# Two layers of a hybrid decoder on one core: constant tables in seven pieces, the input's mean squares ahead of the small projection, three tiles opening the output projection, values of two head pairs in two banks

### What is the reference?

```python
hn = rmsnorm(h, g_mix_pre)                       # x * rsqrt(mean(x*x) + eps) * g
u = hn @ w_in                                    # q, k, v of four mixers, gates, 4 x 1024 merge logits
y = stick_breaking(...), gla(...), mlstm(...), retention(...)   # each: masked scores P, then P @ V
merged = sum(sigmoid(logits[n] + b[n]) * (y[n] @ w_branch[n]) for n in range(4))
h = h + rmsnorm(merged @ w_out, g_mix_post)
h = h + rmsnorm((silu(f @ w_gate) * (f @ w_up)) @ w_down, g_ffn_post)   # f = rmsnorm(h, g_ffn_pre)
```

### What does the change do?

Four things change. The constants are reordered into a first part (the same 257 words) and seven pieces in the order of first use, each loaded by ACT at its own step, and each user waits for its piece alone (`wait_table`; ACT itself waits for the piece two before, since two semaphores alternate). In layer 0 `mean_square_first` runs ahead of `small_first`. The output projection opens with three tiles, the wait on `branch_free` moves ahead of the third tile, DVE makes the `lo` of the third tile's half ahead of its last products, and ACT rounds each half ahead of taking the tile, the last one ahead of the last square. `values` puts the two pairs of a mixer into banks 7 and 4; the meta tokens' matmuls of both pairs are issued with the first pair, each over 64 rows of the array, and so the separate tiles `v0b` and `v0c` and their memsets go.

```diff
+PIECES = [[("ident", 128), ("mean", 128), ("eps", 1)],
+          [("cos", T), ("sin", T)],
+          [("negtri", 128), ("negones", 128), ("negtri0", 32), ("mask_lt", SCW), ("mask_lt0", T)],
+          [("neg_lt", SCW), ("neg_lt0", T)],
+          [("mask_le", SCW), ("mask_le0", T)],
+          [("neg_le", SCW), ("neg_le0", T), ("denind", 32)],
+          [("decay", 4 * SCW), ("decay0", T)],
+          [("headsum", 3 * 32), ("headbc", 6 * P)]]
+PIECE_AT = [0, *itertools.accumulate(sum(w for _, w in piece) for piece in PIECES)]
+ROTATION, KEEP, STICK, GATED, KEYED, DECAYED, NORMED = range(1, len(PIECES))
...
-PROJECT = [("first",), ("group", "mqk1"), ("gate",), ("load_tables", 0), ("silu_tables",),
-           ("group", "gr"), ("load_tables", 1), ("group", "rg"), ("load_tables", 2), ("group", "gqk"),
...
+PROJECT = [("first",), ("group", "mqk1"), ("gate",), ("silu_tables",),
+           ("group", "gr"), ("group", "rg"), ("group", "gqk"),
+           ("conv", 0), ("group", "rq"), ("conv", 1), ("group", "rk"), ("load_tables", ROTATION),
+           ("conv", 2), ("group", "mv"), ("load_tables", KEEP), ("conv", 3), ("group", "gv"), ("load_tables", STICK), ...
+           ... ("group", "sbq"), ("load_tables", GATED), ("turn", "rv"), ("group", "sbk"), ("exp_tables",),
...
+    1: [("load_tables", KEYED), ("gla_soft",), ("sb_mask", 2), ("sb_p", 2)],
+    6: [("load_tables", DECAYED), ("gla_p", 2), ("gla_p", 3), ("ml_em",)],
+    9: [("load_tables", NORMED), ("ml_mask", 1), ("ml_w", 1), ("ml_p", 1)],
...
+OUT_FIRST = 3
+OUT_ORDER = [(n, k) for n in range(OUT_FIRST) for k in range(KT - 2)] + [(n, k) for k in (KT - 2, KT - 1) for n in range(OUT_FIRST)]
...
+        value_banks = [banks[:, n, 0:T] for n in (7, 4)]
+        def wait_table(eng, n):
+            eng.wait_ge(table_loaded[n % 2], 16 * (n // 2 + 1))
...
                 if l == 0:
+                    mean_square_first()
                     small_first(t)
-                    mean_square_first()
...
             def values(l, mix, pair):
+                heads, dst = (2 * pair, 2 * pair + 1), value_banks[pair]
                 for h in heads:
                     wait_p(l, mix, h)
-                mm(ops[:, 0:T], meta_values(mix, pair), M["pt0"][:], start=True, stop=False)
+                if pair == 0:
+                    if mix:
+                        pe.wait_ge(o_free[l], 2 * mix)
+                    else:
+                        pe.wait_ge(ex_free[l], HEADS)
...
+                    for n, rows in enumerate((slice(0, HD), slice(HD, P))):
+                        mm(value_banks[n], M["v0"][rows, mix, :], M["pt0"][rows, :], start=True, stop=False)
                 for h in heads:
-                    mm(ops[head_rows[h], KB1:T], ...)
+                    mm(dst[head_rows[h], KB1:T], ...)
...
             def output(l):                                  # TensorE
-                together([(t, g, 0), (t + 1, g, 1)], OUT_ORDER, ...)
-                pe.wait_ge(branch_free[l], 2 * KT)
-                for m in range(2, KT):
+                together([(t + m, g + m // 2, m % 2) for m in range(OUT_FIRST)], OUT_ORDER, ...,
+                         after={2: lambda: pe.wait_ge(branch_free[l], 2 * KT)})
+                for m in range(OUT_FIRST, KT):
...
             def load_tables(l, n):                          # ScalarE
                 if l == 0:
+                    if n >= 2:
+                        wait_table(act, n - 2)
+                    c = slice(*PIECE_AT[n:n + 2])
+                    act.dma_start(const[:, c], consts[:, c]).then_inc(table_loaded[n % 2], 16)
...
             def output(l):                                  # ScalarE
                 for m in range(KT - 1):
-                    if m:
-                        round_half(2 * G_OUT[l] + m - 1 + ROUND_AHEAD)
+                    if m < KT - 2:
+                        round_half(2 * G_OUT[l] + m + ROUND_AHEAD)
                     take_sublayer(l, 1, t + m, m, q0)
+                round_half(2 * G_OUT[l] + KT - 2 + ROUND_AHEAD)
                 square_sublayer(l, 1, t + KT - 1, KT - 1, q0)
-                round_half(2 * G_OUT[l] + KT - 2 + ROUND_AHEAD)
...
             def branch(l, m):                               # VectorE
+                if m == KT - 1:
+                    rest_of_half(at + REST_AHEAD)
                 for pair in range(2):
...
-                rest_of_half(at + REST_AHEAD)
+                if m < KT - 1:
+                    rest_of_half(at + REST_AHEAD)
```

More of the change, by code:

```diff
@@ L83 @@
 NROWS, FULL_ROW = 11, 5
[L86 to L91, removed]
+PIECES = [[("ident", 128), ("mean", 128), ("eps", 1)],
[6 more added lines that the diff above has]
+          [("headsum", 3 * 32), ("headbc", 6 * P)]]
+CONSTS = [entry for piece in PIECES for entry in piece]
 CONST_W = sum(w for _, w in CONSTS)
+PIECE_AT = [0, *itertools.accumulate(sum(w for _, w in piece) for piece in PIECES)]
+ROTATION, KEEP, STICK, GATED, KEYED, DECAYED, NORMED = range(1, len(PIECES))
 def head_row(pair, i):
@@ L715, in features, with together @@
                 close_tile(last, t)
-            def together(tiles, order, mh, ml, q0, high_ready, low_ready, beside=None):
+            def together(tiles, order, mh, ml, q0, high_ready, low_ready, beside=None, after={}):
                 open_at, seen = {}, -1
@@ L726, in together @@
                     if k == 0:
+                        if n in after:
+                            after[n]()
                         open_at[n] = use_half(g, c), open_tile(t)
@@ L947, in values @@
             def values(l, mix, pair):
[L949 to L954, removed]
+                heads, dst = (2 * pair, 2 * pair + 1), value_banks[pair]
                 for h in heads:
                     wait_p(l, mix, h)
-                mm(ops[:, 0:T], meta_values(mix, pair), M["pt0"][:], start=True, stop=False)
+                if pair == 0:
[3 more added lines that the diff above has]
+                        pe.wait_ge(ex_free[l], HEADS)
+                    name = [k for k, m in V_OF.items() if m == mix][0]
+                    pe.wait_ge(turn_free[l], 2 * TURNS.index(name) + 2)
+                    for n, rows in enumerate((slice(0, HD), slice(HD, P))):
+                        mm(value_banks[n], M["v0"][rows, mix, :], M["pt0"][rows, :], start=True, stop=False)
                 for h in heads:
-                    mm(ops[head_rows[h], KB1:T], M["v"][:, 0, mix, h * HD:h * HD + HD], M["pt"][:, h, 0:256], start=False, stop=False)
+                    mm(dst[head_rows[h], KB1:T], M["v"][:, 0, mix, h * HD:h * HD + HD], M["pt"][:, h, 0:256], start=False, stop=False)
                 for h in heads:
-                    last = mm(ops[head_rows[h], KB2:T], M["v"][:, 1, mix, h * HD:h * HD + HD], M["pt"][:, h, 256:SCW], start=False, stop=True)
+                    last = mm(dst[head_rows[h], KB2:T], M["v"][:, 1, mix, h * HD:h * HD + HD], M["pt"][:, h, 256:SCW], start=False, stop=True)
                 last.then_inc(o_ready[l], 1)
@@ L992, in headbc @@
             def headbc(l):
+                wait_table(pe, NORMED)
                 pe.wait_ge(hrstd_ready, l + 1)
@@ L1033, in output @@
                 q0, g, t = q_start(l), G_OUT[l], TILE[l]["out"]
-                together([(t, g, 0), (t + 1, g, 1)], OUT_ORDER, gathered_h, gathered_l, q0,
-                         lambda k: pe.wait_ge(mh_ready[l], k + 1), lambda k: pe.wait_ge(ml_ready[l], k + 1))
-                pe.wait_ge(branch_free[l], 2 * KT)
-                for m in range(2, KT):
+                together([(t + m, g + m // 2, m % 2) for m in range(OUT_FIRST)], OUT_ORDER, gathered_h, gathered_l, q0,
+                         lambda k: pe.wait_ge(mh_ready[l], k + 1), lambda k: pe.wait_ge(ml_ready[l], k + 1),
+                         after={2: lambda: pe.wait_ge(branch_free[l], 2 * KT)})
+                for m in range(OUT_FIRST, KT):
                     features(t + m, g + m // 2, m % 2, gathered_h, gathered_l, q0)
@@ L1346, in take_out @@
                 act.wait_ge(o_ready[l], n + 1)
-                fn(M["osb"][:, n, :], ops[:, 0:T], ACT.Copy).then_inc(o_free[l], 1)
+                fn(M["osb"][:, n, :], value_banks[n % 2], ACT.Copy).then_inc(o_free[l], 1)
             def sb_soft0(l):
@@ L1634, in scale @@
                 def scale(k):
+                    if n == 1 and k == KT - 1:
+                        wait_taken(dve, TILE[l]["out"] + k)
                     tt(sub[:, k, q0:], sub[:, k, q0:], rstd[:, q0:], ALU.mult).then_inc(post_scaled[l], 1)
@@ L1797, in sb_mask0 @@
             def sb_mask0(l):
+                wait_table(dve, STICK)
                 dve.wait_ge(e0_ready[l], 1)
```

41 lines of the change are left out of this document (21 added, 20 removed).

### Where does the old version spend its time?

How to read it: one execution, slowest core, us unless ns; L and a number is a source line. 1 busy time by engine, 2 the same in 40 slices (tenths; PEclk the granted TensorE clock), 3 DMA queues, 4 the chain that set the end, 5 groups by cost and what they waited for, 6 DMA issues and landing times.

```text
span 969.3 us, 18939 instructions
## 1 busy us (share of the span) xinstructions
PE 952.8 (98%) x7398; PEld 901.3 (93%) x7398; DVE 601.9 (62%) x928; ACT 515.4 (53%) x825; POOL 78.3 (8%) x72
## 2 busy tenths in 40 slices
PE   8989999999999999999999999999999999999998
PEld 6989888899998999999989999888999899999886
DVE  6757566357856655563458785664678566565543
ACT  6534754475456544454456446644755665444542
POOL 1000000000031222220100000000000322122000
PEclk9999999999999999999999999999999999999999
DMA  7855444346552655555544654454465546656652
GB/s 207 286 177 170 131 131 149 110 132 164 173 183 79 214 174 172 175 164 187 172 131 151 186 168 149 131 156 135 131 174 175 174 131 186 197 180 196 216 177 85
DMA packets 164987, 159.42 MB, mean 164 GB/s; under 512 B 9771, under 2 KB 157726, under 8 KB 164542
## 3 DMA queue, kind: packets, MB, share of 16 engines
q1 hardware_dynamic: 163806, 155.17, 51.9%
q10 hardware_dynamic: 928, 3.33, 0.9%
q0 software_dynamic: 192, 0.07, 0.0%
HBM read 156.37 MB, written 1.06 MB: 162 GB/s over the span
## 4 chain that ended last, share of the span: by engine, by line
PE 93%; DVE 4%; DMA 2%; issue 1%; ACT 1%; SPq 0%; DVEq 0%
PE banks L701 25%; PE banks L703 25%; PE banks L702 24%; PE banks L1092 2%; PE banks L1094 2%; PE banks L1093 2%; DMA raw<-in_w_in 2%; PE banks L736 1%; PE banks L751 1%; PE banks L733 1%; PE banks L732 1%; DVE lo L1589 1%; PE banks L959 1%; PE banks L957 1%; DVE term L1909 1%
## 5 line engine op out<-in xcount | busy, mean ns | idle before, releaser
L1589 DVE TENSOR_TENSOR lo<-raw,hi 128x1024 fp32r<-128x1024 f32 (+1 forms) x287 | 347.8, 1216 | 147.5 <-ACT hi L1176 147.1
L701 PE MATMUL banks<-xh,hi 128*128 128x272 f32 (+1 forms) x1456 | 420.6, 289 | 3.4 <-ACT xh L1232 3.3
L703 PE MATMUL banks<-xh,lo 128*128 128x272 f32 (+1 forms) x1456 | 416.7, 286 | 0.0
L702 PE MATMUL banks<-xl,hi 128*128 128x272 f32 (+1 forms) x1456 | 416.0, 286 | 0.0
L1176 ACT ACTIVATE hi<-raw 128x1024 fp32r<-128x1024 f32 (+1 forms) x287 | 300.2, 1048 | 133.4 <-PE banks L703 43.5
L701 PEld LDWEIGHTS banks<-xh,hi 128*128 128x128 f32 x1456 | 275.1, 189 | 9.3 <-issue 4.0
L703 PEld LDWEIGHTS banks<-xh,lo 128*128 128x128 f32 x1456 | 275.2, 189 | 0.0
L702 PEld LDWEIGHTS banks<-xl,hi 128*128 128x128 f32 x1456 | 274.8, 189 | 0.0
L1282 ACT ACTIVATE gates<-banks,par 128x272 f32<-128x272 f32 (+1 forms) x64 | 30.8, 481 | 95.8 <-PE banks L703 93.1
L2082 POOL TENSOR_TENSOR silu_g<-silu_g,rstd 128x272 f32<-128x272 f32 (+1 forms) x44 | 54.6, 1242 | 217.0 <-ACT silu_g L1470 217.0
L2075 POOL TENSOR_TENSOR sq<-sq 128x272 f32<-128x272 f32 (+1 forms) x18 | 20.1, 1114 | 602.5 <-ACT sq L1443 602.2
(11 more groups left out here) (285 smaller groups left out, 1426.6 us busy)
## 6 DMA issues: line engine op xcount, KB each, us to landing
raw<-in_w_in SPq DMA_DIRECT2D x54, 1024.0 KB, 5.2
raw<-in_ffn_w_gate SPq DMA_DIRECT2D x22, 1024.0 KB, 5.4
raw<-in_ffn_w_up SPq DMA_DIRECT2D x22, 1024.0 KB, 5.3
raw<-in_ffn_w_down SPq DMA_DIRECT2D x19, 1024.0 KB, 5.1
raw<-in_w_out SPq DMA_DIRECT2D x8, 1024.0 KB, 5.4
raw<-in_w_in SPq DMA_DIRECT2D x12, 512.0 KB, 4.3
raw<-in_w_branch SPq DMA_DIRECT2D x12, 512.0 KB, 5.6
raw<-in_ffn_w_down SPq DMA_DIRECT2D x4, 768.0 KB, 4.4
```

The costliest lines, as they stand in the source:

```text
L701: mm(dst, wh, mh, start=start, stop=False)
L702: mm(dst, wh, ml, start=False, stop=False)
L703: return mm(dst, wl, mh, start=False, stop=stop)
L1589: tt(half_of(lo, g, c), half_of(raw, g, c), half_of(hi, g, c).bitcast(F32), ALU.subtract).then_inc(lo_ready, 2 if g in G_MIX else 1)
```

### How fast was the old version?

| | us |
|---|---|
| median of 3 runs | 966.07 (964.9 to 967.71) |
| the profiled execution | 971.42 |
| its span | 969.3 |
| TensorE busy in it | 952.8 |
| VectorE, ScalarE, GpSimd busy | 601.9, 515.4, 78.3 |

### What was expected?

TensorE, busy 952.8 of 969.3 us, was taken as the bound. Terms 4.8 + 0 + 1.0 + 2.3 + 2.1 = 10.2, less 0.2, took 971.42 to 961.4; carrying over 5.35 gave 956.1 us, range 952.8 to 961.0.

### What happened to the run time?

The kernel now needs 0.72% less time.

The changed kernel takes 960.93 us (median of 5 runs, 960.73 to 962.09); the kernel before, run beside it, 967.67 (median of 5, 964.9 to 973.56). The ratio is 0.9928, with a 95% interval of 0.9904 to 0.9953: 0.7% faster, and clear of the noise. Two later series gave 0.9941 (0.9928 to 0.9955) and 0.9944 (0.9932 to 0.9957). The time is 4.8 us above the forecast of 956.1. That it lies inside the predicted range, which ends at 961.0, is luck: the changed kernel's medians in the two later series, 961.69 and 961.64, lie just outside. The profiled executions differ by 971.42 - 962.09 = 9.3 us, their spans by 10.1; the timed runs by only 6.7, and in the later series by 5.8 and 5.5. Where the other 3 to 4 us are is what the experiments are about.

The account below looks back on a forecast made before the run.

Parts of the forecast that it names:

- Tables, 4.8: Layer 0, 32 to 51 us: moving the three 1 MB table thirds away ends TensorE's wait on `xh`, gaining 4.8 us.
- TensorE then loses neither 53.37 - 50.04 = 3.3 us nor the half clock behind it: Layer 0: with the weight load landing at 47.9, TensorE saves 3.3 us waiting, 1.5 at half clock and 0.2, together 5.0.
- I carry the difference over whole: Whole kernel: other runs lie 5.35 us below the profiled one; the same difference takes the forecast from 961.4 to 956.1 us.
- The second rival: Early stall in layer 0 is mostly the profiler's: tables bring 1.7 instead of 4.8 us, time 959.2; chance 0.14.
- 8.72 has its cause in the 1 MB beside it: Layer 0, weight load issued at 42.67: its 8.72 us come from the last table third moving beside it.
- Pieces, 0: Seven table pieces at their new places: their delays to weight loads are covered, cost 0; 1.5 us plus half clock if cover fails.
- Mean squares, 1.0: Start of layer 0: mean square's matmuls fill TensorE's gap before the small projection; 1.0 us gained, 1.7 becomes a new wait.
- ACT frees the gate's bank at 33.51 + 0.47 = 34.0 as now: Layer 0, second half of gr: the bank it needs comes free no earlier, at 34.0 us, limiting the gain to 1.0.
- Values, 2.3: Mixers' values, both layers: paired 64-row meta matmuls take 0.66 us once per mixer, saving 0.26 to 0.31 each, 2.3 us in all.
- The first rival: Mixers' values: the 64-row meta halves run in sequence, costing 1.6 us instead of gaining 2.3; time 960.0; chance 0.08.
- Output, 2.1: Output projection: earlier `lo`, third tile not held, shorter wait behind the norm; 1.05 us per layer, 2.1 us in both.
- the lower end: Lower end of the predicted range: gains of 5.0 + 2.0 + 3.5 + 2.4 = 12.9 us and some tenths, giving 952.8 us.

### Why was the prediction right or wrong?

**Tables, 4.8: wrong.** The failed steps are "TensorE then loses neither 53.37 - 50.04 = 3.3 us nor the half clock behind it", taken as a gain against every run, and "I carry the difference over whole". The size was right for the one run that had the stall: it cost 5.1 us by the stages, for 5.0. But the profiled 971.42 lay 5.35 us above the median because it held this stall; subtracting the stall from it and then carrying the 5.35 over took the same microseconds off twice. Against an ordinary run the tables are worth 0 to 1 us (0.9 by undoing, 0.8 by doing it alone, the latter's interval touching 0). In the first stage, at the same clock, the pieces changed nothing in either order (98.3 us against 98.4, and 98.3 against 98.3). The second rival had the mechanism nearly right (the stall is not in the other runs) and the wrong cause: the profiler adds nothing; the execution was a rare slow one. It named 1.7 for the tables, and what is left is under 1. My argument against it, "8.72 has its cause in the 1 MB beside it", took one row for a cause: three other loads with the same 1 MB beside them landed in 4.9, 4.9 and 5.5 us, and in the slow one only one sixteenth was late. The row that should have warned me is the earlier trace rows together with the medians of the earlier trace rows: loads land in 5.2, and one of 8.7 is an outlier, seen once.

In the prediction I set the Trainium skill's DMA: Bandwidth & Descriptors, section Queues, rings and completion order, beside the 8.72: rings that share the 16 engines take turns. With the same 1 MB beside the load two other profiles of the kernel before show 4.9. The measurement decides: sharing alone did not delay this load. What did delay it stays open.

**Pieces, 0: right.** No wait of TensorE on a rounding appears between 60 and 160 us, and the stage that holds most of this stretch, from the scores to `headbc`, differs between kernels by the values alone: with the tables in pieces and the old values it is 100.9 us, for 101.0 before.

**Mean squares, 1.0: right in size, one step wrong.** The order and the new waits came as described, and undoing the order costs 1.1 by time, 0.8 to 1.5 in the first stage at the same clock. But the step "ACT frees the gate's bank at 33.51 + 0.47 = 34.0 as now" failed: ACT took the gate's tile at 31.9, 32.6 and 31.0 in three profiles (starts) against 33.5, 34.0 and 33.3, and TensorE waited 0.7, 0 and 0 us there, not 1.7. In the changed kernel this is 6.9 us behind the landing of the load ahead, which came at 25.0, 25.7 and 24.1 (26.4 in the earlier trace rows); in the two later profiles of the kernel before, a rounding shortly ahead of the tile waits 0.6 us for TensorE, so the tile moves when TensorE does. What the prediction left out is how much the clock of the first 20 us varies between runs. It had the small projection at full clock in every run; two of the three profiles of the changed kernel show that, the third does not. The part beyond about 1 of the first stage's 2.4 us is the clock, and with three profiles against two its size is chance in part.

**Values, 2.3: right.** 0.66 us for the pair was predicted and measured; the stages gain 1.1 in layer 0 and 1.0 in layer 1, together 2.1; 1.7 by time. The first rival is out.

**Output, 2.1: half right.** Layer 0 gave 0.8 + 0.3 = 1.1 as forecast: `add_sublayer` follows `rstd` at once, as DVE's timeline of the changed kernel shows.

```profile
284.57 0.44 DVE L1658 TENSOR_TENSOR sub<-sub,rstd 128x272 f32<-128x272 f32 x1 [1.58 <-ACT rstd L1232]
```

Layer 1 gave 0.1 + 0.3 = 0.4. I had written that the halves are rounded 1 to 1.5 us later and that TensorE needs them later still, but not that the last rounding, now ahead of a square, can wait for its load and hold the square. With the rounding behind the square the stage ahead of layer 1's `root` falls to 82.4, the 1.0 that the three tiles bring, and 0.3 to 0.4 behind the norm is given back in each layer. The rounding ahead of the square in layer 0 and behind it in layer 1 would have both, about 0.6 by the table (0.9 less 0.3); it wasn't tried.

The terms as measured are 0.5 for the tables (0 to 1), 1.9 for the rest of the first stage (mean squares and clock), 2.1 for the values and 1.5 for the output, together 6.0 against the forecast 10.0; the timed gains are 6.7, 5.8 and 5.5. The tables alone are 4.3 of the difference. What the first stage gave beyond the forecast and what layer 1's output fell short of it nearly cancel, which is luck.

One slip in the prediction's numbers did no harm: the lower end was added up from 2.0 and 3.5 where the bounds given are 2.7 and 3.7; with these it is about 952.3.

### What carries over to other kernels?

When the profiled execution lies above the other runs by much more than they scatter, look for one event of that size in it before any sum is made, and take it out of both sides; a gain from removing it holds for the rare run alone. Ask of a long wait whether its cause (here a transfer of 8.7 us) stands once or repeats, and how much lateness the reader of the data has to spare. Where runs of one kernel scatter, see whether their granted clock goes with it, and compare parts at the same clock. A rounding or copy put ahead of work on the path must have its data by then in every stage, not in the first only.

### What did the runs show of the hardware?

The first 20 us run in two ways. In two of the three profiles of the changed kernel the granted clock is 1.00 throughout; in the third TensorE first waits 0.4 us for a DMA of parameter rows and 0.4 for ACT's diagonals, and the clock then falls towards half (waits within the first 20 us, and windows):

```profile
PE banks L779 <- ACT sq L1224: 0.4, 1, 0.4
PE banks L1146 <- DMA prows<-in_ml_norm: 0.4, 1, 0.4
```

```profile
8.00:12.00 4.00, 3.43 (x20) 0.98 0.96 266
12.00:16.00 4.00, 4.00 (x14) 0.59 0.67 206
16.00:20.00 4.00, 4.00 (x28) 1.00 0.35 121
```

That profile reached the scores at 97.2 us, the other two at 96.5 and 95.6. All three profiles of the kernel before have 0.50 to 0.57 there in 12 to 16 us. What decides between the two is open. Of the nine profiles with the mean squares first, the five in which the clock falls all have a wait of 0.4 to 0.6 us for the parameter rows, which ends between 8.1 and 8.7 us, and the four that keep 1.00 have none. With the output projection put back, TensorE stood 0.6 us at 11 us, for the diagonals, and kept its clock. That the wait for the rows is the cause was not tested: with the mean squares put back the clock fell without it.

A 1 MB load with another of 1 MB issued 1.9 us behind it on ACT's queue took 4.9, 4.9, 5.5 and 8.7 us in four profiles. In the last, fifteen of the sixteen increments of its semaphore came within 5.1 us; what held back the sixteenth was not found.
